# Second block of a hybrid layer: twenty pairs of projection tiles by seven block products, gates and branch vectors through memory, one merge stage

### What does this kernel compute?

```python
h = _rmsnorm(x, norm_g)
p = h @ w_in                        # widths 512 x 9, then 1024 x 3
(u, v, z_a, x_b, b_g, c_g, z_b, x_c, z_c, g_a, g_b, g_c) = jnp.split(p, _split_points(), axis=-1)
y_a = (_gmlp_branch(u, v, ln_g, ln_b, w_s, b_s) * silu(z_a)) @ w_pa          # 512 -> 1024
y_b = (_shortconv_branch(x_b, b_g, c_g, conv_w, conv_b) * silu(z_b)) @ w_pb  # conv of 3 taps over c_g * x_b, times b_g
y_c = (_pool_branch(x_c, w_pool, pool_scale) * silu(z_c)) @ w_pc             # running means of 2, 4, 8, 16 tokens
merged = sigmoid(g_a) * y_a + sigmoid(g_b) * y_b + sigmoid(g_c) * y_c
return _rmsnorm(x + merged @ w_o, final_g)
```

### What was edited?

The 24 gate tiles and the 16 tiles of the convolved branch (`bx`, `bc`, `bb`, `bz`) are taken out of their places and computed one after the other as 20 pairs (`P`). A pair is a 2 x 2 block product: two tiles of output channels, two halves of the width, two halves of the tokens. It is done by seven products of 512 x 512 blocks of the tokens with 512 x 128 of the weights, 12 matmuls each, in Winograd's order of the sums. Sums of the normed tokens (`TH`, `TL`, four of them, in high and low parts) are made once, ahead of the pairs; sums of the weights (`S1` to `S4`) are made by VectorE for each pair. The products go to three single banks, of which one takes four products and one two, with an eviction after each: ScalarE copies out the first three, VectorE adds the next three. The weight ring has four places of half the size in this stage.

The gates, after their sigmoid, are written to memory from three staging rows (`stage`), and the results of the first two branches too. After `cx`, `cz` and `pl` comes one merge stage of 24 branch tiles in the order c, a, b, which loads gates and branch results back and splits the latter on chip; `w3` follows as before. The token sums, the transposes `ws` and the tiles `sg` are interleaved with `au`, `v2` and `az`.

```diff
-def merge_panels(s):
-    for kind, i in zip(MERGE_KIND[s], MERGE_ORDER[s]):
-        PANELS.append(([(s + kind, 2 * i), (s + kind, 2 * i + 1)], 1))
-merge_panels("a")
-for _n in ("bx", "bc", "bb", "bz"):
-    pair(_n, 4)
-merge_panels("b")
+SEVEN = [("g", s, i) for s in range(3) for i in range(4)] + [("b", i, kind) for i in range(2) for kind in range(4)]
+for _p in range(len(SEVEN)):
+    PANELS.append(([("P", _p, j) for j in range(7)], 1))
 PANELS.append(([("plw", 0)], 0))
 pair("cx", 4)
 pair("cz", 4)
-merge_panels("c")
...
+MERGE_ORDER = "cab"
+for _n in MERGE_ORDER:
+    pair(_n + "p", 8)
...
+for _p in range(len(SEVEN)):
+    _banks = (("X1a", "X1b", "A0a"), ("A1a", "A1b", "X0a"))[_p % 2]
+    FILLS += [(("P", _p, j), _banks["abc".index("acabaca"[j])]) for j in range(7)]
...
+TAIL = [(n, t) for n in ("cx", "cz", "pl") for t in range(4)] + [(n + "p", f) for n in MERGE_ORDER for f in range(8)]
...
+        def seven_weights(p, j):
+            quarter = raw[:, SLOT[PANEL_OF["P", p, 0][0]]]
+            return (quarter[:, 0:KW, 0:P], S1[:], S2[:], quarter[:, KW:KD, 0:P], S3[:], S4[:],
+                    quarter[:, KW:KD, P:2 * P])[j]
...
+            def gate_store(p):
+                kind, i, n = SEVEN[p]
+                sp.wait_ge(stage_done, 3 * p + 3)
+                freed(sp, ("P", p, 6))
+                for h in range(2):
+                    row, t = D * i + 256 * n + P * h, 2 * p + h
+                    sp.dma_start(g2_scr[row:row + P, :], stage[t % 3][:]).then_inc(x1_out[t % 3], 16)
...
+            def seven_act(p, j):
+                kind, i, n = SEVEN[p]
+                key = ("P", p, j)
+                if j in (0, 1, 2):
...
+                    if p:
+                        freed(act, ("P", p - 1, 3 + j))
+                    A((c1, c5, c2)[j][:], psum(key), ACT.Copy).then_inc(evicted[BUF[key]], 1)
...
+            def high_m(f):
...
+                A(NH[f // KW][:, f % KW, :], M[:, f, :], ACT.Copy).then_inc(m_hi, 1)
+            for s in MERGE_ORDER:
+                for f in range(8):
+                    r = RING[s + "p", f] + 2
+                    if r < len(RING_KEYS):
+                        hi(RING_KEYS[r])
+                    else:
+                        filled(act, ("ap", 7))
+                        hi(("w3", f - 6))
+                    if s == "c":
+                        if f % 4 == 0:
+                            act.wait_ge(gin_in[f // 4], 64 + 64)
+                        A((AVH, BVH)[f // 4][:, f % 4, :], (avec, bvec)[f // 4][:, f % 4, :], ACT.Copy).then_inc(branch_hi, 1)
+                    if s == "b" and f < 4:
+                        high_m(f)
...
+            def seven_sums(p, ns):
+                panel = PANEL_OF["P", p, 0][0]
+                quarter = raw[:, SLOT[panel]]
+                w11, w12 = quarter[:, 0:KW, 0:P], quarter[:, KW:KD, 0:P]
+                w21, w22 = quarter[:, 0:KW, P:2 * P], quarter[:, KW:KD, P:2 * P]
+                if ns[0] == 0:
+                    dve.wait_ge(w_in_s[SLOT[panel]], LOADED[panel])
+                for n in ns:
+                    if n == 1 or n == 3:
+                        dve.wait_ge(s_made, 4 * p + (1 if n == 1 else 3))
+                    dst, left, right, op = ((S1, w21, w22, ALU.add), (S2, S1[:], w11, ALU.subtract), (S3, w11, w21, ALU.subtract),
+                                            (S4, w12, S2[:], ALU.subtract))[n]
+                    TT(dst[:], left, right, op).then_inc(s_made, 1)
...
+                TT(dst[:, cols], psum(key), (c1, c5, c2)[j - 3][:], ALU.add).then_inc(evicted[BUF[key]], 1)
...
+                    if j in (3, 4, 5) or j == 6 and kind == "b" and n in (1, 2):
+                        seven_dve(p, j)
+                    q = 7 * p + j + 4
+                    if q < 7 * PAIRS7:
+                        seven_lo(q // 7, q % 7)
+                    elif j in (4, 6):
+                        lo(("cx", j // 2 - 2))
...
+            def merge(s, f):
+                key = (s + "p", f)
+                filled(dve, key)
+                if s == "c":
+                    if f == 0:
+                        dve.wait_ge(gate_in2, 16 * KD)
+                    TT(M[:, f, :], psum(key), M[:, f, :], ALU.mult).then_inc(evicted[BUF[key]], 1)
+                    dve.wait_ge(branch_hi, 8 + f + 1)
+                    t, r, h = ((AVL, avec, AVH), (BVL, bvec, BVH))[f // 4]
+                    TT(t[:, f % 4, :], r[:, f % 4, :], h[:, f % 4, :].bitcast(f32), ALU.subtract).then_inc(branch_lo, 1)
+                    return
+                if s == "a" and f == 0:
+                    dve.wait_ge(gate_in2, 32 * KD)
+                if s == "b" and f % 2 == 0:
+                    dve.wait_ge(z_in[f // 2], 16 + 32)
+                G = (GA if s == "a" else GB)[f][:]
+                TT(G, psum(key), G, ALU.mult).then_inc(evicted[BUF[key]], 1)
+                if s == "a" or f >= 4:
+                    freed(dve, key)
+                    if s == "a":
+                        freed(dve, ("cp", f))
+                    else:
+                        dve.wait_ge(m_added_d, f + 1)
+                    TT(M[:, f, :], M[:, f, :], G, ALU.add).then_inc(m_added_d, 1)
+                else:
+                    low_m(f)
+            for s in MERGE_ORDER:
+                for f in range(8):
+                    r = RING[s + "p", f] + 2
+                    if r < len(RING_KEYS):
+                        lo(RING_KEYS[r])
...
+            MOVING = (high_low(0, 0), summed(0), summed(1), high_low(1, 0), summed(2), high_low(1, 1), summed(3))
+            def seven(p):
+                for j in range(7):
+                    key = ("P", p, j)
+                    if p < 2 and j < 2:
+                        b = BUF[key][:2]
+                        free_of(b, key)
+                    begin(key)
+                    if p == 0 and j in (1, 2, 4, 6):
+                        pe.wait_ge(t_low, {1: 1, 2: 2, 4: 3, 6: 4}[j])
+                    pe.wait_ge(w_lo, UNIT[key] + 1)
+                    high, low = seven_home(WH, p, j), seven_home(WL, p, j)
+                    opens = j in (0, 1, 3)
+                    for i in range(KW):
+                        xh, xl = MOVING[j](i)
+                        mm(psum(key), high[:, i, :], xh, start=opens and i == 0, stop=False, skip_group_check=not opens)
+                        mm(psum(key), high[:, i, :], xl, start=False, stop=False, skip_group_check=not opens)
+                        last = mm(psum(key), low[:, i, :], xh, start=False, stop=i == KW - 1, skip_group_check=not opens)
+                    end(last, key)
...
+            for s, branch, n in (("c", of(BH, BL), 4), ("a", of(AVH, AVL), 8), ("b", of(BVH, BVL), 12)):
+                for f in range(8):
+                    tile((s + "p", f), branch, (lambda k: pe.wait_ge(branch_lo, n + k + 1)) if f == 0 else None)
...
-            for n, s in ((1, "b"), (2, "c")):
-                for f in range(8 if n == 1 else 4):
-                    freed(pool, (s + "p", f))
-                    if n == 1:
-                        freed(pool, ("ap", f))
-                    else:
-                        pool.wait_ge(m_added, f + 1)
-                    TT(M[:, f, :], M[:, f, :], Gm[:, f % 4, :], ALU.add).then_inc(m_added, 1)
+            for f in range(4):
+                freed(pool, ("bp", f))
+                pool.wait_ge(m_added_d, f + 1)
+                TT(M[:, f, :], M[:, f, :], GB[f][:], ALU.add).then_inc(m_added, 1)
```

More of the change, by code:

```diff
@@ L303, in hybrid_kernel @@
+        S1, S2, S3, S4 = (at(f"S{i + 1}", [P, KW, P], o) for i, o in enumerate((200.5, 202.5, 98.5, 204.5)))
+        c1, c2, c5 = (at(f"c{n}", [P, HALF], o) for n, o in ((1, 176.5), (2, 178.5), (5, 196.5)))
+        stage = [at(f"stage{i}", [P, SEQ], 164.5 + 4 * i) for i in range(3)]
         PLH, PLL, PLR = (at(n, [P, KW, P], o, d) for n, o, d in (("PLH", 200.5, f32r), ("PLL", 202.5, f32r),
                                                                  ("PLR", 202.5, f32)))
-        Ga, Sa = at("Ga", [P, 2, SEQ], 34.5), at("Sa", [P, 2, SEQ], 42.5)
@@ new lines, in b_store @@
+            def b_store(i):
+                for h in range(2):
+                    sp.wait_ge(b_product, 2 * i + h + 1)
+                    row = P * (2 * i + h)
+                    sp.dma_start(bv_scr[row:row + P, :], Y[:, h, :]).then_inc(vec_out, 16)
+            pair_panels("az", A_Z)
+            seven_panel(0)
+            seven_panel(1)
+            for t in range(4):
+                sp.wait_ge(sg_mul, t + 1)
+                sp.dma_start(av_scr[t * P:(t + 1) * P, :], Y[:, t, :]).then_inc(vec_out, 16)
@@ L681, in _, with gate_load @@
+            for p in range(2, len(SEVEN)):
+                seven_panel(p)
+                if p - 2 < 12:
+                    gate_store(p - 2)
+                if p == 18:
+                    b_store(0)
+            last = ("P", len(SEVEN) - 1, 6)
+            def gate_load(s, f, dst, signal):
+                row = D * "abc".index(s) + P * f
```

(252 more changed lines are left out.)

262 lines of the change are left out of this document (124 added, 138 removed).

### What did one profiled run look like?

The page is one execution under the profiler, slowest core; times in us unless marked ns, Lnnn a source line. Parts: engine busy times, 40 slices in busy tenths (PEclk is TensorE's granted clock), DMA queues, the critical chain, the costliest instruction groups (busy, mean ns, idle before and its releaser), DMA issues.

```text
span 2236.6 us, 24016 instructions
## 1 busy us (share of the span) xinstructions
PE 2195.9 (98%) x10212; PEld 1817.9 (81%) x10212; DVE 871.1 (39%) x898; ACT 619.3 (28%) x801; POOL 277.3 (12%) x515
## 2 busy tenths in 40 slices
PE   7999999989999999999999989999999999999998
PEld 6888888867888888888888868888888888888877
DVE  4236565747432323323333373442213312432152
ACT  4246665233323211202202242121111211222221
POOL 1475393000100000000000030100000001000000
PEclk9999999999999999999999999999999999999999
DMA  6533234765311201201102242011211011111132
GB/s 158 113 101 108 95 109 137 184 242 176 125 38 57 76 19 57 73 21 58 56 21 75 94 171 80 1 39 47 66 38 57 29 56 53 57 48 41 45 124 93
DMA packets 152702, 180.92 MB, mean 81 GB/s; under 512 B 25075, under 2 KB 126100, under 8 KB 152340
## 3 DMA queue, kind: packets, MB, share of 16 engines
q1 hardware_dynamic: 143120, 156.72, 22.4%
q10 hardware_dynamic: 9476, 22.67, 3.1%
HBM read 147.26 MB, written 30.93 MB: 80 GB/s over the span
## 4 chain that ended last, share of the span: by engine, by line
PE 90%; DVE 5%; issue 2%; ACT 2%; DMA 1%; SPq 1%; POOL 0%; DVEq 0%; POOLq 0%; ACTq 0%
PE A L1710 15%; PE A L1712 15%; PE A L1711 15%; PE X L1710 6%; PE X L1711 6%; PE X L1712 6%; PE X L1972 6%; PE X L1973 6%; PE X L1974 6%; PE A L1972 2%; PE A L1974 2%; PE A L1973 2%; PE X L1835 1%; PE X L1867 1%; PE A L1856 1%
## 5 line engine op out<-in xcount | busy, mean ns | idle before, releaser
L1203 DVE TENSOR_TENSOR WL<-raw,WH 128x1024 fp32r<-128x1024 f32 (+1 forms) x174 | 193.4, 1112 | 673.1 <-ACT WH L743 673.0
L1710 PE MATMUL A<-XBH,WH 128*128 128x512 f32 x952 | 370.7, 389 | 0.5 <-DVE WL L1203 0.5
L1712 PE MATMUL A<-XBH,WL 128*128 128x512 f32 x952 | 370.4, 389 | 0.0
L1711 PE MATMUL A<-XBL,WH 128*128 128x512 f32 x952 | 370.3, 389 | 0.0
L743 ACT ACTIVATE WH<-raw 128x1024 fp32r<-128x1024 f32 (+1 forms) x174 | 164.8, 948 | 645.6 <-PE A L1712 368.4
L1710 PEld LDWEIGHTS A<-XBH,WH 128*128 128x128 f32 x952 | 178.7, 188 | 37.9 <-issue 0.9
L1712 PEld LDWEIGHTS A<-XBH,WL 128*128 128x128 f32 x952 | 178.7, 188 | 37.1
L1711 PEld LDWEIGHTS A<-XBL,WH 128*128 128x128 f32 x952 | 178.7, 188 | 37.0
L1972 PE MATMUL X<-W2H,H 128*128 128x512 f32 x512 | 199.5, 390 | 0.0
L1974 PE MATMUL X<-W2H,H 128*128 128x512 f32 x512 | 199.2, 389 | 0.0
L1973 PE MATMUL X<-W2L,H 128*128 128x512 f32 x512 | 199.2, 389 | 0.0
(11 more groups left out here) (464 smaller groups left out, 3415.9 us busy)
## 6 DMA issues: line engine op xcount, KB each, us to landing
raw<-in_w_in SPq DMA_DIRECT2D x49, 1024.0 KB, 5.2
raw<-in_w_ff_in SPq DMA_DIRECT2D x16, 1024.0 KB, 5.4
rawk<-in_w_ff_out SPq DMA_DIRECT2D x16, 1024.0 KB, 5.0
g_scr<-gst ACTq DMA_DIRECT2D x32, 256.0 KB, 2.8
x_scr<-xr ACTq DMA_DIRECT2D x16, 512.0 KB, 2.6
xr<-x_scr SPq DMA_DIRECT2D x16, 512.0 KB, 4.4
xtok<-in_x SPq DMA_DIRECT2D x8, 512.0 KB, 7.4
gin<-g_scr SPq DMA_DIRECT2D x8, 512.0 KB, 3.8
```

Source lines behind the costliest of these rows:

```text
L1203: TT(unit_home(WL[:, r, 0:kb, :], key), unit_of(raw[:, SLOT[p], 0:kb, :], key, i), unit_home(WH[:, r, 0:kb, :], key).bitcast(f32), ALU.sub ...
L1710: mm(dst, WH[:, r, k, :], xh, start=(k == 0), stop=False)
L1711: mm(dst, WH[:, r, k, :], xl, start=False, stop=False)
L1712: return mm(dst, WL[:, r, k, :], xh, start=False, stop=(k == kb - 1))
```

### How fast was the old version?

| | before |
|---|---|
| median of 3 runs | 2240.9 us (2240.25 to 2242.34) |
| profiled execution, its own time | 2238.32 us |
| its span | 2236.6 us |
| PE busy | 2195.9 us, 98% of the span, 10212 matmuls |
| DVE, ACT, POOL busy | 871.1, 619.3, 277.3 us (39%, 28%, 12%) |
| DMA, bytes moved | 180.92 MB, mean 81 GB/s |
| chain that ended last | PE 90%, DVE 5%, issue 2%, ACT 2%, DMA 1% |
| granted clock | 0.995 |

### What did the forecast say?

PE was taken to bound the second block, every matmul worth its pitch: 2240.9 - 54.4 + 1.5 + 7.6 + 2.5 + 2 = 2200.1 us; the forecast was 2199 us, range 2188 to 2212.

### What happened to the run time?

The edit saved 1.4% of the run time.

The changed kernel takes 2210.1 us (median of four runs, 2207.97 to 2214.38) against 2241.19 us for the kernel before, a ratio of 0.9863 with a 95% interval of 0.9846 to 0.9881: about 31 us less. The forecast was 2199 us in a range of 2188 to 2212.

A forecast was written before the change was run, and what follows sets the result against it.

The forecast's parts named there:

- The saving, 54.4 us: Twenty pairs of tiles: 84 matmuls instead of 96 per pair, so 240 fewer at 0.227 us, saving 54.4 us.
- Inside the stage I expect no wait: Twenty pairs: PE never waits, as a pair lasts 19.0 us and VectorE works 10 us in it, ScalarE less.
- The convolution may cost a little: Pairs of the convolved branch: the convolution might cost a little; no size was given.
- Every new wait is paid in full: Second block, bound by PE: each new wait of PE adds its full length to the time.
- Starting the stage (token sums, first weight sums): Start of the pair stage: making token sums and first weight sums costs 1.5 us.
- The first tile after pl waits for the low parts of pl's result: First cp tile, now directly after pl: reaches its last quarter before the last low part is ready; PE loses 7.6 us.
- The last merge, 2.5 us forecast: Last merge, first four tiles: a series of 6.6 us each against 5.4 us of matmuls leaks about 2.5 us.
- Loading gates, vectors and weights back: Merge stage: some 20 MB return over about 130 us, mostly densely queued around the a tiles; 2 us, most doubtful.
- The four terms of the sum: Costs set against the saving: stage start 1.5, first cp tile 7.6, last merge 2.5, loading back 2 us.
- The way to a slower kernel that was named: Reused banks emptied late in most of 140 products, 0.45 us each: 63 us, about 2262 us; slower given 0.05.

### Why the forecast held, and which step of it failed

The change takes 240 matmuls away and gave 31 us of the 54.4 us that they are worth. The main cause of the gain is that plain count: PE runs the block back to back at one matmul per 0.2267 us before and after, and in the twelve gate pairs (1484 to 1713 us) not one starts late, although each product's bank has to be emptied within one other product, 2.7 us. The main cause of what is missing is that VectorE empties a bank late in three of the eight pairs of the convolved branch: 14.8 us of the 26.0 by which the span fell less than 54.4.

**The saving, 54.4 us: right.** The profile counts 9972 matmuls instead of 10212.

**"Inside the stage I expect no wait": this is the step that failed.** It was argued from averages: some 10 us of VectorE's work in a pair of 19 us. "The convolution may cost a little" stood beside it, but nothing for it in the sum. For the gate pairs it held. For the others two things were overlooked. First, the seventeenth pair's first addition writes the rows that the finished result of the branch's first half is stored from, and SyncE issued that store behind a 1 MB weight panel, so its second half went out 2.7 us late and the two took 7.6 us to land instead of 2.7. VectorE waited 7.8 us, PE started 6.3 us late, and then ran a product of twelve matmuls at about half the clock, 9.0 us in all. With the store issued ahead of the panel the kernel took 2201.2 us instead of 2211.7. Second, the two pairs with the convolution give VectorE four operations of 1.2 us each more within 7 us, the second addition behind them ends 2.0 us after PE was due to use its bank (in eleven of the twelve gate pairs 1.7 us before), and that costs 2.1 and 3.7 us. With the shifted taps cut to 16 tokens (most of the convolution left out) the kernel took 2203.9 us instead of 2211.7 and those stops were gone. Whether another order of VectorE's work would do the same was not tried.

**"Every new wait is paid in full": too little.** The 6.1 us idle cost 9.0 us, and a stop of 1.85 us idle cost 2.1 or 3.7 us, because the clock fell after it or didn't.

**Starting the stage (token sums, first weight sums), 1.5 us forecast:** 0.7 us measured, from 1361 us to the first pair.

**The first tile after pl waits for the low parts of pl's result, 7.6 us forecast: the right mechanism, 6.7 us measured.** The four low parts come 3.6 us apart, and no gate tiles cover them any more. With the store moved, the same tile lost 8.3 us, as more of it ran at the low clock; with pl woven into the cz tiles as well 3.8 us, and the kernel took 2197.4 us instead of 2201.2.

**The last merge, 2.5 us forecast:** 1.6 us more than before, of which the forecast mechanism made 0.9. The series with GpSimd's addition was as long as reckoned: the additions came 6.6 us apart against 5.4 us of matmuls, and one low weight made PE start 0.9 us late. Another 0.9 us came at the first w3 tile, from a chain that the forecast didn't have: last low weight made, 1 MB of `w_o` loaded, its high and its low part made.

**Loading gates, vectors and weights back, 2 us forecast around the a tiles:** nothing there. PE never waited for a gate or a branch vector, though the second block's traffic reached 301 GB/s over 20 us. The one load that PE did wait for is that of `w_o` just named; it took 4.8 us, before 5.2, so dense traffic wasn't the cause.

So 13.6 us of costs were forecast and some 24 us came, with 1.9 us more that arose ahead of the changed code, where the traces of the same kernel differ by as much. The four terms of the sum were 4.6 us too high together, which hid a third of the 14.8 us that it didn't have. The forecast of 2199 us missed by 11 us and stayed in the range by 2 us, which is luck: the step that failed cost more than all the others. The way to a slower kernel that was named, banks emptied late in most of the 140 products, was the right mechanism in the wrong place: it happened in three pairs of twenty, and for reasons of those pairs. With the store moved, pl woven in and the taps cut, the kernel took 2192.0 us, and the trace shows no late matmul in any pair; that closes the account but for 4.4 us in the last merge and the first w3 tile, of which 2.6 us were there before, and 2.2 us at the first cp tile.

### What carries over to other kernels?

When PE is the bound and the saving is a count of matmuls, the saving can be counted (here it came to the matmul), and the forecast is about stops: go through each stage for its own worst pair, not for the mean load of an engine, and follow every buffer that is rewritten back to the transfer that still reads it, with its place in the issuing queue. A small store that frees a buffer goes ahead of a large load that isn't urgent. Reordered work also takes away the cover from chains that used to hide behind it; rows of the old trace sized that cost within a microsecond here (7.6 us against 6.7).

### What did the runs show of the hardware?

A stop of PE costs more than its idle time, and not always the same. After 6.1 us idle the next twelve matmuls came some 0.43 us apart instead of 0.227 (2.7 us more). After the same 1.85 us idle in the nineteenth pair the clock fell in both traces of the changed kernel (3.7 us lost) and not in the one with the store moved (2.1 us lost), and in the fifteenth pair, idle for as long, it fell in none of them (2.1 us lost). What decides it stays open. The Trainium skill ("TensorE: Matmul & The Clock Gate", What's actually happening) says that the throttled level is the default and activity lifts it; the granted clock of 0.76 and 0.56 in the 10 us around the stop of 6.1 us and of 1.00 in the 5 us after it agrees.

A store of 512 KB took 2.7 us to land when nothing had been issued just ahead of it, and 7.3 and 7.9 us (two stores, one behind the other) when a load of 1 MB had been issued 0.4 us ahead of the first from the same engine. The Trainium skill ("DMA: Bandwidth & Descriptors", Issuing engines are not separate DMA queues) says that transfers share the same 16 DMA engines and interleave whoever issues them; a store from another engine's queue was not tried here, so whether that would have helped is open.
